# A hybrid decoder layer: gather ahead of the first query, maxima between transpositions, weights scaled and kept first, halves together, a new beginning

## The chip, the cores and the metric

The kernel runs on one core of a Trainium2 chip. The metric is device time in microseconds; before the change three runs took 1156.72 to 1158.54, with a median of 1157.56.

## The reference

One layer over 512 tokens of width 1024, in float32. `h` goes through one wide projection; its columns feed a differential attention and a chunked gated delta rule, both of 8 heads, whose outputs are merged by gates. Then come a gated MLP with a causal convolution and a gated per-layer embedding.

```
h = rmsnorm(x) ; qa, ka, va, qb, kb, vb, zb, bb, ab, gl = split(h @ w_in)
logits = qa_j . ka_j + bias[rel_bucket(q - k)],  causal;   w = softmax_0 - lam * softmax_1
oa = rmsnorm(w @ va) ; ob = rmsnorm(delta_rule(conv(qb, kb, vb), beta(bb), g(ab))) * silu(zb)
   (delta rule: chunks of 64, A = I + strict(k_beta k^T * decay), solved for every chunk)
x += (sig(g0) * (oa @ w_a) + sig(g1) * (ob @ w_b)) @ w_out
x += (silu(conv(h2 @ w_up)_g) * conv(h2 @ w_up)_v) @ w_down
x += sigmoid(h3 @ w_ple_gate) * (p @ w_ple_proj)
```

## The kernel before, in words

Everything is written out by hand: each engine has its own program, and semaphores join them. PE does nearly all the time weight products: a weight tile of 1024 x 128 (a chunk) is split into a high and a low part (`w_hi`, `w_lo`), and for each of its 8 blocks three products of 512 columns are made (high by high, low by high, high by low): one `step` of `gemm` (L567). ACT or POOL makes the high part, POOL the low one (L497). `Fill` hands out these steps, so that the other products of PE stand between counted steps, and the order on each engine is fixed by the order in the code. SP issues the loads.

The beginning (up to about 44 us): x is read in four tiles, ACT squares each (L1103) and makes its root, DVE scales it (L1623), PE transposes it (L611, L620), ACT takes the high part and DVE the low (L1639). Then come 24 products for the 16 gate columns (`ba`), and the eight key chunks. The T5 bias is made from a line of 384 distances (L616), written to memory, read back skewed (`slope`), reversed by products with a flip matrix (L646) and copied (L1645). The gates (L1663 to L1671) are summed by products (L634, L635). After each key chunk stand `key_products` (L662) and on DVE `lower` (L1790 to L1792).

The lead turn (about 91 to 150 us) inverts 16 lower triangles for all heads together, on DVE: `gather` (L1800, L1801), `scale_rows`, 31 substitutions of two instructions each (`substitute`, L1818 and L1820), `turn_back`. Head 0 of the attention is woven in: `prep` (L1683) makes normed queries and keys, PE makes `scores(h, i)` (L703), DVE `maxima(h, i)` adds the bias (L1713) and reduces (L1718), ACT `softmax` (L1158), DVE `combine` (L1728 to L1730) scales and subtracts, PE `turn_w` (L710) transposes, and ACT `keep_w` (L1164) copies the result to `wT`. Then follow eight turns: turn `h` does the delta rule of head `h` and the attention of head `a = h + 1`, a quarter (i = 0 to 3) at a time. In turns 0 to 3 the inverses are completed by halves: products of 64 x 64 (L790 and L801). After the turns come the merging, the MLP and the ple part.

The bias of a quarter is read on DVE with:

```
def bias_of(h, near):
    return bias[:, bass.ds(h, 1), 256 - near:256].rearrange("p a b -> p (a b)")
```

## Time and profile before

| what | value |
|---|---|
| three runs, median (range) | 1157.56 us (1156.72 to 1158.54) |
| profiled execution, own time | 1157.37 us |
| its span | 1155.6 us |
| granted TensorE clock over the span | 0.999 |
| PE busy | 1121.9 us, 97% |
| DVE / ACT / POOL busy | 57% / 48% / 55% |

The profiled execution lies 0.2 us below the median, and outside its span 1.8 us pass. A row of a timeline gives the start, the duration, the engine, the line of the kernel, the operation with output and inputs, and in brackets how long the engine had been idle and what ended that; "issue" means that nothing in the profile did. The durations of matmuls overlap their successors: the distance between starts is what one costs.

### The profile page before, as it was taken

Reading aid. Unit: us, or ns where it says so; the run is one execution under the profiler, and the core shown is the slowest. Engines: PE = TensorE matmul, PEld = TensorE weight load, DVE = VectorE, ACT = ScalarE, POOL = GpSimd, SP = SyncE. Lnnn points to the kernel's source line nnn. Section 1 sums busy time; section 2 is a strip of 40 time slices with the busy share of each in tenths; the row PEclk is TensorE's granted clock in tenths of the full one; section 3 lists DMA queues with packets and bytes.
Section 4 is the critical chain, followed back from the end, with each engine's and each line's share of the span. In section 5 each row is a group of like instructions: output and inputs, shape, how many; then the busy total and the mean of one; then the engine's idle time right before and its main releaser. Section 6 shows DMA issues by size and latency. Waiting matters only on the chain.

```text
span 1155.6 us, 16770 instructions
## 1 busy us (share of the span) xinstructions
PE 1121.9 (97%) x5498; PEld 898.1 (78%) x5498; DVE 659.6 (57%) x1043; ACT 550.9 (48%) x888; POOL 640.3 (55%) x769
## 2 busy tenths in 40 slices
PE   6999989999999999999999999999999999999998
PEld 4786667777777777667878888888888888888876
DVE  4567977767666776862213324576776515731644
ACT  4584657566565656551322124544444314433542
POOL 6476255646554564645456554576576744573452
PEclk9999999999999999999999999999999999999999
DMA  8255031331404123223223523233333432332223
GB/s 244 69 138 133 17 102 39 82 88 32 103 17 119 36 66 101 73 56 88 77 76 107 182 73 91 85 104 113 100 91 91 120 99 73 109 96 78 77 80 89
DMA packets 196636, 104.36 MB, mean 90 GB/s; under 512 B 3943, under 2 KB 195418, under 8 KB 196570
## 3 DMA queue, kind: packets, MB, share of 16 engines
q1 hardware_dynamic: 196188, 103.39, 32.1%
q8 instruction: 34, 0.56, 0.2%
q14 instruction: 33, 0.26, 0.1%
q10 hardware_dynamic: 381, 0.15, 0.0%
HBM read 101.40 MB, written 2.13 MB: 90 GB/s over the span
## 4 chain that ended last, share of the span: by engine, by line
PE 41%; POOL 25%; issue 23%; DVE 8%; ACT 3%; DMA 1%; POOLq 0%; SPq 0%; DVEq 0%; ACTq 0%
PE bank L567 30%; POOL w_lo L497 25%; PE bank L703 2%; PE bank L717 1%; DVE prod L1818 1%; DVE xs L1820 1%; PE bank L710 1%; PE bank L662 1%; DMA x_tok<-in_x 1%; PE bank L927 1%; DVE pr L1730 1%; DVE oa_lo L1986 0%; PE bank L914 0%; DVE pr L1729 0%; PE bank L924 0%
## 5 line engine op out<-in xcount | busy, mean ns | idle before, releaser
L497 POOL TENSOR_TENSOR w_lo<-w_raw,w_hi 128x256 fp32r<-128x256 f32 x692 | 556.5, 838 | 255.6 <-ACT w_hi L1080 249.8
L567 PE MATMUL bank<-hn_hi,w_hi 128*128 128x512 f32 x1000 | 407.7, 408 | 2.5 <-POOL w_lo L497 1.6
L567 PE MATMUL bank<-hn_hi,w_lo 128*128 128x512 f32 x1000 | 391.0, 391 | 0.0
L567 PE MATMUL bank<-hn_lo,w_hi 128*128 128x512 f32 x1000 | 390.4, 390 | 0.0
L567 PEld LDWEIGHTS bank<-hn_hi,w_hi 128*128 128x128 f32 x1000 | 189.0, 189 | 45.4 <-issue 10.6
L567 PEld LDWEIGHTS bank<-hn_hi,w_lo 128*128 128x128 f32 x1000 | 188.0, 188 | 40.3
L567 PEld LDWEIGHTS bank<-hn_lo,w_hi 128*128 128x128 f32 x1000 | 188.8, 189 | 34.2 <-issue 1.2
L512 POOL CAST w_hi<-w_raw 128x1024 fp32r<-128x1024 f32 x70 | 78.8, 1126 | 216.6 <-PE bank L567 125.6
L1080 ACT ACTIVATE w_hi<-w_raw 128x1024 fp32r<-128x1024 f32 x111 | 117.9, 1062 | 77.7 <-PE bank L567 69.8
L2111 DVE SCALAR_TENSOR_TENSOR u<-vr,pt,u 128x511 f32<-128x511 f32 x88 | 90.5, 1029 | 8.0 <-DVE u L2111 0.2
L567 PE MATMUL bank<-fa_hi,w_hi 128*128 128x512 f32 x176 | 68.5, 389 | 0.0
L567 PE MATMUL bank<-fa_lo,w_hi 128*128 128x512 f32 x176 | 68.5, 389 | 0.0
L567 PE MATMUL bank<-fa_hi,w_lo 128*128 128x512 f32 x176 | 68.5, 389 | 0.0
L2105 DVE TENSOR_TENSOR vr<-bank,rs 128x512 f32<-128x512 f32 x44 | 30.4, 692 | 64.9 <-PE bank L567 61.9
L1544 ACT ACTIVATE u<-vr,pt 128x512 f32<-128x512 f32 x44 | 35.9, 817 | 33.9 <-DVEq L2106 33.1
L1549 ACT ACTIVATE fa_hi<-tn 128x512 fp32r<-128x512 f32 x22 | 13.9, 633 | 67.7 <-DVE tn L2123 67.7
L2145 DVE TENSOR_TENSOR x<-x,bank 128x512 f32 x16 | 11.0, 688 | 61.2 <-PE bank L567 60.6
L1158 ACT ACTIVATE pr<-bank,ast 128x128 f32<-128x128 f32 (+3 forms) x64 | 33.9, 529 | 19.4 <-DVE ast L1718 15.9
L2041 DVE TENSOR_TENSOR sg<-sg,bank 128x512 f32<-128x512 f32 x8 | 5.5, 688 | 62.8 <-PE bank L567 62.8
L1494 ACT ACTIVATE sg<-bank 128x512 f32<-128x512 f32 x12 | 7.2, 599 | 66.3 <-PE bank L567 66.3
L567 PEld LDWEIGHTS bank<-fa_hi,w_lo 128*128 128x128 f32 x176 | 33.0, 188 | 6.9
L567 PEld LDWEIGHTS bank<-fa_hi,w_hi 128*128 128x128 f32 x176 | 33.0, 188 | 6.9
(313 smaller groups left out, 1645.0 us busy)
## 6 DMA issues: line engine op xcount, KB each, us to landing
w_raw<-in_w_in SPq DMA_DIRECT2D x73, 512.0 KB, 6.8
w_raw<-in_w_up SPq DMA_DIRECT2D x44, 512.0 KB, 3.7
w_raw<-in_w_down SPq DMA_DIRECT2D x16, 512.0 KB, 3.9
crow<-cum_rows_out SPq DMA_DIRECT2D x16, 256.0 KB, 5.8
w_raw<-in_w_br_a SPq DMA_DIRECT2D x8, 512.0 KB, 3.9
w_raw<-in_w_br_b SPq DMA_DIRECT2D x8, 512.0 KB, 3.9
w_raw<-in_w_out SPq DMA_DIRECT2D x8, 512.0 KB, 4.0
w_raw<-in_w_ple_gate SPq DMA_DIRECT2D x8, 512.0 KB, 4.1
```

The costliest lines, as they stand in the source:

```text
L497: ins = pool.tensor_tensor(wlo[c.slot][:, ks, :], raw[c.slot][:, ks, :], whi[c.slot][:, ks, :].bitcast(F32), ALU.subtract)
L512: pool.tensor_copy(whi[c.slot][:, :, :], raw[c.slot][:, :, :]).then_inc(high_ready, 1)
L567: mm = pe.matmul(acc, w[c.slot][:, i, :], xx[:, x0 + i, :], start=(i == 0 and n == 0), stop=last)
L662: mm = pe.matmul(tiles(b)[:, t, :], key(h)[:, s], key(h)[:, s], start=True, stop=True)
L703: mm = pe.matmul(bank[3 + j][:, 0:(i + 1) * P], qa[s, i * P:(i + 1) * P], ka[s, 0:(i + 1) * P], start=True, stop=True)
L710: mm = pe.transpose(bank[3][:, t * P:(t + 1) * P], pr[0][:, t * P:(t + 1) * P], ident)
L1080: done(nc.scalar.activation(whi[c.slot][:, :, :], raw[c.slot][:, :, :], ACT.Copy), high_ready, c.number + 1)
L1158: done(nc.scalar.activation(pr[j][:, 0:w], bank[3 + j][:, 0:w], ACT.Exp, bias=ast[:, 2 + j:3 + j], scale=-1.0, accum_out=ast[:, 4 + j:5 + j]),
L1544: done(nc.scalar.activation(u[:, :], v[:, :], ACT.Identity, bias=col(PA_FBIAS + q * KF, f), scale=col(PA_TAP[2] + q * KF, f)), "u_made", 2 ...
L1549: done(nc.scalar.activation(fa_hi[:, 8 * FFN_HALF[part] + pair, :], tn[:, :], ACT.Copy), "fa_hi", f + 1)
L2105: done(V.tensor_tensor(v[:, :], bank[c.bank][:, :], rs[:, :], ALU.mult), bank_free[c.bank], c.uses + 1)
L2111: link(V.scalar_tensor_tensor(out=u[:, back:], in0=v[:, 0:T - back], scalar=col(PA_TAP[j] + q * KF, f), in1=u[:, back:], op0=ALU.mult, op1 ...
```

## The change

Nothing that is computed changes. Beginning: five idle products of zeros before the first transposition and one after the last of tile 3; the second tile of x ahead of the constants; DVE squares tile 1; the gate columns are loaded alone, with high and low parts side by side in one weight, so that two products a block do, among the steps of key chunk 0; the line of distances is laid the other way round, and the skewed read lands in `bias` itself, read backwards by the adds; the gates' chain on DVE comes after the taps of key head 0. Lead turn: clearing and gather before the first query, substitutions 0 to 4 before the key of head 0, and the second transposition back (`turn_again`) after head 1's first maxima. Turns: `combine(a, 0)` ahead of `at_` and `qeg`, `keep_w(a, 0)` ahead of `ob_r`, the halves of two groups in one block (`halves`). Later: `low_b` spread, `ob_sum(7)` two steps on, first product pairs of the norms interleaved, one split of the ple weights ahead.

```diff
-    r = 255 - np.arange(LINE)
+    r = 255 - np.arange(LINE)[::-1]
...
             for t in range(NT):
                 sp.dma_start(x_tok[:, t, :], x[0, t * P:(t + 1) * P, :]).then_inc(sem(f"x_in{t}"), 16)
-                if t == 0:
-                    sp.dma_start(sq[:, :], consts[:, 0:C_HOT * P]).then_inc(sem("consts_in"), 16)
-            load(stream.ba.at(0), w_in0, COLS["ba"])
+                if t == 1:
+                    sp.dma_start(sq[:, :], consts[:, 0:C_HOT]).then_inc(sem("consts_in"), 16)
+            gate_cols = w_in0[:, COLS["ba"]:COLS["ba"] + 16].rearrange("(k p) n -> p k n", p=P)
+            sp.dma_start(raw[0][:, :, 0:16], gate_cols).then_inc(arrived[0], 16)
...
+            sp.wait_ge(sem("line_out"), 16)
+            skew = bass.AP(tensor=dram_line.tensor, offset=1, ap=[[1, P], [LINE, H], [1, 256]])
+            sp.dma_start(bias[:, :, :], skew).then_inc(sem("bias_in"), 16)
...
+            pool.wait_ge(arrived[0], 16)
+            pool.tensor_copy(whi[0][:, :, 0:16], raw[0][:, :, 0:16]).then_inc(high_ready, 1)
+            pool.wait_ge(high_ready, 1)
+            pool.tensor_tensor(whi[0][:, :, 16:32], raw[0][:, :, 0:16], whi[0][:, :, 0:16].bitcast(F32),
+                               ALU.subtract).then_inc(low_ready, 1)
...
+            def idle_product():
+
+                pe.matmul(bank[1][:, :], wT[:, 0, 0:P], wT[:, 0, :], start=True, stop=True)
+
+            pe.wait_ge(sem("eps_set"), 5)
+            for n in range(5):
+                idle_product()
             pe.wait_ge(sem("consts_in"), 16)
             for t in range(NT):
-                if t == NT - 1:
+                if t == 2:
...
-            pe.wait_ge(sem("lines_in"), 16 * 2)
-            pe.wait_ge(sem("eps_set"), 4)
-            pe.matmul(bank[6][0:H, 0:LINE], tab[:, :], hot[:, :], start=True, stop=True).then_inc(sem("line_mm"), 1)
+            idle_product()
...
-            run(gemm(stream.ba.at(0), hn_hi, hn_lo, ready=("h_split", 0)))
-            f = Fill(*[gemm(stream.keys.at(n), hn_hi, hn_lo) for n in range(H)],
+            def gate_products(i):
+
+                pe.wait_ge(low_ready, 1)
+                pe.wait_ge(sem("h_split"), i + 1)
+                for n, xx in enumerate((hn_hi, hn_lo)):
+                    mm = pe.matmul(bank[0][0:32, :], whi[0][:, i, 0:32], xx[:, i, :],
+                                   start=(i == 0 and n == 0), stop=(i == KD - 1 and n == 1))
+                if i == KD - 1:
+                    mm.then_inc(product_ready, 1)
+
+            f = Fill(gemm(stream.keys.at(0), hn_hi, hn_lo, ready=("h_split", 0)))
+            for i in range(3):
+                gate_products(i)
+            for i in range(KD):
+                f.step(1)
+                if i + 3 < KD:
+                    gate_products(i + 3)
+            f = Fill(*[gemm(stream.keys.at(n), hn_hi, hn_lo) for n in range(1, H)],
                      *[gemm(stream.first.at(n), hn_hi, hn_lo) for n in range(len(FIRST))])
             f.step(2)
             pe.wait_ge(sem("ba_gates"), 1)
             for t in range(NT):
-                mm = pe.transpose(bank[5][:, t * 16:t * 16 + 16], ba_sb[:, t * P:(t + 1) * P], ident[0:16, 0:16])
+                mm = pe.matmul(bank[5][:, t * 16:t * 16 + 16], ba_sb[:, t * P:(t + 1) * P], pick[0:32, :], start=True, stop=True)
             mm.then_inc(sem("ba_T"), 1)
-            f.step(6)
+            pe.wait_ge(sem("lines_in"), 16 * 2)
+            pe.wait_ge(sem("eps_set"), 4)
+            pe.matmul(bank[6][0:H, 0:LINE], tab[:, :], hot[:, :], start=True, stop=True).then_inc(sem("line_mm"), 1)
+            f.step(5)
...
-            f.step(2)
-            pe.wait_ge(sem("slope_in"), 16)
-            pe.wait_ge(sem("line_ready"), 1)
-            for n in range(H // 2):
-                if n >= 2:
-                    pe.wait_ge(sem("bias_ready"), n - 1)
-                pe.matmul(bank[6 + n % 2][:, :], flip, slope[:, 2 * n:2 * n + 2, :].rearrange("p a b -> p (a b)"),
-                          start=True, stop=True).then_inc(sem("bias_mm"), 1)
-            f.step(4)
+            f.step(1)
...
+            def halves(g):
+
...
+                for n in range(8):
+                    m = g * 8 + n
+                    at = slice(n * HEAD, (n + 1) * HEAD)
+                    if g < H // 2 - 1:
+                        low = pe.matmul(bank[(7, 5)[g % 2]][UP, at], lt6[LOW, m + 8, :], xf[LOW, m + 8, UP],
+                                        start=True, stop=True)
+                    high = pe.matmul(bank[(5, 7)[g % 2]][LOW, at], lt6[UP, m, :], xf[UP, m, UP], start=True, stop=True)
+                if g < H // 2 - 1:
+                    low.then_inc(sem("inverse_u"), 1)
+                high.then_inc(sem("inverse_x"), 1)
...
-                if h < H // 2:
+                if h < 2:
                     half_low(h)
+                elif h < H // 2:
+                    halves(h)
                 f.step(before[5])
                 if attention:
                     turn_w(a, 2)
-                if h < H // 2:
-                    half_high(h)
+                if h == 0:
+                    half_high(0)
+                if h == 1:
+                    halves(1)
...
-            f.step(1)
+            f.step(3)
...
-            for t in range(NT):
+            for n, (t, t0) in enumerate(((0, 0), (2, 1), (3, 3))):
                 act.wait_ge(sem(f"x_in{t}"), 16)
                 link(nc.scalar.activation(junk[:, :], x_tok[:, t, :], ACT.Square, accum_out=ss0[:, t:t + 1]))
-                link(nc.scalar.activation(lnx[:, t:t + 1], ss0[:, t:t + 1], ACT.Ln, bias=sm[:, 28:29], scale=1.0 / D))
-                done(nc.scalar.activation(rs0[:, t:t + 1], lnx[:, t:t + 1], ACT.Exp, scale=-0.5), "x_r", t + 1)
+                if t == 2:
+                    act.wait_ge(sem("x_sq"), 1)
+                these = slice(t0, t + 1)
+                link(nc.scalar.activation(lnx[:, these], ss0[:, these], ACT.Ln, bias=sm[:, 28:29], scale=1.0 / D))
+                done(nc.scalar.activation(rs0[:, these], lnx[:, these], ACT.Exp, scale=-0.5), "x_r", n + 1)
...
                     high_a(range(H - 1, H))
                 if attention:
                     softmax(a, 0)
-                if h > 0:
-                    ob_r(h - 1)
                 if h == 0:
+                    place_rows()
                     pair_copy(0)
                     pair_copy(1)
                 if attention:
                     keep_w(a, 0)
+                if h > 0:
+                    ob_r(h - 1)
                 gate_z(h, gate_at("zb"))
                 if attention:
                     first_tap(a, 0, at("qb"))
...
+                if stage == 1:
+                    high(stream.ple.at(3))
                 act.wait_ge(sem("n_sum"), stage + 1)
                 rsqrt(rs[:, :], bank[4][:, :], 1.0 / D, "n_r", stage + 1)
...
             def bias_of(h, near):
-                return bias[:, bass.ds(h, 1), 256 - near:256].rearrange("p a b -> p (a b)")
+                return bias[:, bass.ds(h, 1), near - 1::-1].rearrange("p a b -> p (a b)")
...
             def lead_turn(at):
 
+                substitute(0, 5)
                 prep(0, 1)
-                substitute(0, 3)
                 maxima(0, 0)
-                substitute(3, 5)
+                substitute(5, 7)
                 combine(0, 0)
-                substitute(5, 8)
+                substitute(7, 8)
                 maxima(0, 1)
                 substitute(8, 10)
                 combine(0, 1)
...
+                if h == 0:
+                    turn_again()
                 if h > 0 and halves_ob(h - 1):
                     low_ob(h - 1)
+                if attention:
+                    combine(a, 0)
                 dve.wait_ge(sem("qk"), h + 1)
                 dve.wait_ge(sem("dec"), h + 1)
                 done(V.tensor_tensor(flat(at_), bank[6][:, :], flat(dec), ALU.mult), "qk_read", h + 1)
+                if not attention:
+                    low_a(range(5, 7))
                 dve.wait_ge(sem("eg"), h + 1)
                 done(V.tensor_tensor(flat(qeg), qb[:, :], flat(eg), ALU.mult), "qeg", h + 1)
-                if attention:
-                    combine(a, 0)
-                else:
-                    low_a(range(5, 7))
                 if h > 0:
...
+            steps(conv(0, 1, stream.keys.at(0)))
+            dve.wait_ge(sem("ba_T"), 1)
...
+            dve.wait_ge(sem("line_mm"), 1)
+            done(V.tensor_copy(line[:, :], bank[6][0:H, 0:LINE]), "line_ready", 1)
...
+            link(V.memset(xs[:, :, :], 0.0))
+            gather()
             prep(0, 0)
-            gather()
             scale_rows()
+            dve.wait_ge(sem("bias_in"), 16)
             LINKS = {}
             lead_turn(place(stream.lead, TURN))
```

PE at the beginning of its program, before: transpositions of x and of the parameters (`prow`), the line product (L616), and the first products of the gate columns.

```order
L611 MATMUL bank<-sq,x_tok 128x128 x18
L605 MATMUL bank<-sq,prow 128x124
L606 MATMUL bank<-sq,prow 128x88
L607 MATMUL bank<-sq,prow 128x88
L611 MATMUL bank<-sq,x_tok 128x128 x6
L616 MATMUL bank<-hot,tab 8x384
L620 MATMUL bank<-sq,x_tok 128x128 x8
L567 MATMUL bank<-hn_hi,w_hi 128x512
```

The same place after, where L611 is the idle product and L641 a gate product:

```order
L611 MATMUL bank<-wT 128x512 x5
L626 MATMUL bank<-sq,x_tok 128x128 x12
L620 MATMUL bank<-sq,prow 128x124
L621 MATMUL bank<-sq,prow 128x88
L622 MATMUL bank<-sq,prow 128x88
L626 MATMUL bank<-sq,x_tok 128x128 x12
L611 MATMUL bank<-wT 128x512
L633 MATMUL bank<-sq,x_tok 128x128 x8
L641 MATMUL bank<-hn_hi,w_hi 32x512
L641 MATMUL bank<-hn_lo,w_hi 32x512
```

The line product has left this place, and the parameters' transpositions come a tile sooner.

DVE from the first query of the lead turn on, before:

```order
L1683 SCALAR_TENSOR_TENSOR qa<-qa_raw,sm,sqr 128x512
L1800 STREAM_TRANSPOSE li<-dd 128x1024
L1801 STREAM_TRANSPOSE ksum<-li 128x32
L1802 MEMSET xs 128x1024
L1807 TENSOR_TENSOR kz<-kz,gates 128x32
L1809 STREAM_TRANSPOSE kzb<-kz 128x32
L1810 COPY xs<-kzb 128x32
L1811 TENSOR_TENSOR li<-li,kzb 128x1024
L1683 SCALAR_TENSOR_TENSOR ka<-ka_raw,pt,sqr 128x512
```

The same place after (lines 2075, 1837 and 1838 are the clearing and the gather, 1720 a prep):

```order
L2075 MEMSET xs 128x1024
L1837 STREAM_TRANSPOSE li<-dd 128x1024
L1838 STREAM_TRANSPOSE ksum<-li 128x32
L1720 SCALAR_TENSOR_TENSOR qa<-qa_raw,sm,sqr 128x512
L1843 TENSOR_TENSOR kz<-kz,gates 128x32
L1845 STREAM_TRANSPOSE kzb<-kz 128x32
L1846 COPY xs<-kzb 128x32
L1847 TENSOR_TENSOR li<-li,kzb 128x1024
L1854 TENSOR_TENSOR prod<-li,xs 128x31
```

Gather and clearing moved ahead of the query; five pairs of L1854 and L1856 now stand before the key's prep.

DVE early in a turn (of turns 1 to 6), before:

```order
L1704 TENSOR_TENSOR ob_low<-sqo,o_high 128x512
L1897 TENSOR_TENSOR at_<-bank,dec 128x512
L1899 TENSOR_TENSOR qeg<-qb,eg 128x512
L1728 RECIPROCAL ast<-ast 128x2
L1729 TENSOR_SCALAR pr<-pr,ast,sm 128x128
L1730 SCALAR_TENSOR_TENSOR pr<-pr,ast 128x128
```

And after, under the lines of the changed kernel:

```order
L1741 TENSOR_TENSOR ob_low<-sqo,o_high 128x512
L1765 RECIPROCAL ast<-ast 128x2
L1766 TENSOR_SCALAR pr<-pr,ast,sm 128x128
L1767 SCALAR_TENSOR_TENSOR pr<-pr,ast 128x128
L1939 TENSOR_TENSOR at_<-bank,dec 128x512
L1943 TENSOR_TENSOR qeg<-qb,eg 128x512
```

The three instructions of `combine` moved past `at_` and `qeg`.

## Rows read from the trace of the kernel before

**Rows 1.** The page, part 1: busy time of each engine, share, instructions.
```profile
PE 1121.9 (97%) x5498; PEld 898.1 (78%) x5498; DVE 659.6 (57%) x1043; ACT 550.9 (48%) x888; POOL 640.3 (55%) x769
```

**Rows 2.** PE's waits over the span: released by, total us, times, longest.
```profile
PE bank L611 <- DVE x_tok L1623: 9.8, 3, 9.2
PE bank L710 <- DVE pr L1730: 9.3, 11, 2.5
PE bank L703 <- ACT wT L1164: 2.5, 5, 0.7
PE bank L567 <- POOL w_lo L497: 1.6, 1, 1.6
...
PE bank L567 <- DVE oa_lo L1986: 1.1, 1, 1.1
...
PE bank L739 <- DVE sqo L1972: 0.8, 1, 0.8
```

**Rows 3.** Windows, PE: stretch, its length, busy (matmuls), PEclk, DMA share, GB/s.
```profile
20.00:22.56 2.56, 2.56 (x7) 1.00 0.34 86
23.06:27.82 4.76, 4.76 (x22) 1.00 1.09 308
91.20:161.50 70.30, 63.37 (x396) 1.00 0.26 67
35.82:39.64 3.82, 3.29 (x9) 1.00 0.21 44
```

**Rows 4.** Timeline of DVE, 0 to 40 us.
```profile
13.80 1.10 DVE L1623 TENSOR_SCALAR x_tok<-x_tok,sm 128x1024 f32<-128x1024 f32 x1 [0.99 <-ACT sm L1105]
...
31.21 0.66 DVE L1671 SCALAR_TENSOR_TENSOR gates<-gates,sm 128x32 f32<-128x32 f32 x1
...
35.00 1.53 DVE L1744 SCALAR_TENSOR_TENSOR o_b<-bank,pt,o_b 128x511 f32<-128x511 f32 x2
```

**Rows 5.** Timeline of PE, 0 to 45 us.
```profile
32.48 0.30 PE L634 MATMUL bank<-gates,sq 128*128 128x32 f32 x2
```

**Rows 6.** Timeline of DVE, 86 to 162 us.
```profile
90.01 0.42 DVE L1790 TENSOR_TENSOR lt<-bank,dec 64x256 f32<-64x256 f32 x1 [1.05 <-PE bank L662]
...
94.37 0.75 DVE L1683 SCALAR_TENSOR_TENSOR qa<-qa_raw,sm,sqr 128x512 f32<-128x512 f32 x1 [3.17 <-issue]
95.16 2.07 DVE L1800 STREAM_TRANSPOSE li<-dd 128x1024 f32<-128x1024 f32 x1
...
97.78 0.91 DVE L1802 MEMSET xs<- 128x1024 f32 x1 [0.28 <-DVE ksum L1801]
...
116.78 1.30 DVE L1730 SCALAR_TENSOR_TENSOR pr<-pr,ast 128x256 f32<-128x256 f32 x1
...
156.99 0.69 DVE L1897 TENSOR_TENSOR at_<-bank,dec 128x512 f32<-128x512 f32 x1
157.72 0.92 DVE L1899 TENSOR_TENSOR qeg<-qb,eg 128x512 f32<-128x512 f32 x1
```

**Rows 7.** Timeline of all engines, 263 to 276 us (turn 2).
```profile
265.16 0.69 ACT L1240 ACTIVATE sqo<-bank,sm 128x512 f32<-128x512 f32 x1 [2.91 <-PE bank L736]
...
272.58 0.84 DVE L1730 SCALAR_TENSOR_TENSOR pr<-pr,ast 128x256 f32<-128x256 f32 x1
...
273.47 0.20 PEld L710 LDWEIGHTS bank<-sq,pr 128*128 128x128 f32 x2 [0.27 <-DVE pr L1730]
```

**Rows 8.** Timeline of PE at 154.3 us; then L790's group, 173.5 to 176.
```profile
154.34 0.21 PE L763 MATMUL bank<-dd 32*32 32x32 f32 x1
...
L790 PE MATMUL bank<-o_a,lt x16: 218/218/267, 173.9 to 174.9; 64*64 64x64 f32 x16
```

**Rows 9.** Windows: length; busy of PE, PEld, DVE, ACT, POOL; clock, DMA.
```profile
101.98:105.94 3.96, 3.94 (x19) 3.23 (x20) 3.76 (x6) 0.00 (x0) 3.74 (x5) 1.00 0.48 132
145.70:151.50 5.80, 4.96 (x24) 3.73 (x23) 5.25 (x17) 0.78 (x2) 0.00 (x0) 1.00 0.61 159
```

**Rows 10.** Line L1713's group: count, ns min/median/max, forms.
```profile
L1713 DVE TENSOR_TENSOR bank<-bank,bias x64: 289/423/433, 105.9 to 485.4; 128x256 f32<-128x256 f32 x48, 128x128 f32<-128x128 f32 x16
```

195 lines of the change are left out of this document (101 added, 94 removed).

## The prediction

> **What bounds the kernel now.** I read the busy line first [rows 1]: PE is busy 1121.9 of 1155.6 us, so only about 34 us are not PE work, and a change gains either by taking work off PE or by closing one of its waits. The table of PE's waits [rows 2] says where these are: 9.2 us before the first transposition, 9.3 us in eleven waits for the scaled weights of L1730, 2.5 us in five waits for `wT`, 1.6 once for a POOL split, and single waits of 1.1 and 0.8. The windows [rows 3] give the price of a product and the place of the waits: from 23.06 to 27.82 us 21 matmuls of 512 columns start in 4.76 us, 0.227 each, the pitch of 2.4 GHz; from 20.00 to 22.56 six start in 2.56, 0.427 each, the pitch of 1.2 GHz, although the granted clock of both stretches is printed as 1.00. A gemm step (three products) is thus 0.68 us. From 91.20 to 161.50 PE is busy 63.37 of 70.30: the lead turn alone holds 6.9 us of idle time. The profiled execution took 1157.37, the median shown is 1157.56; the sum is made against 1157.37 and 0.2 is added at the end.
>
> **The new beginning.** (a) The last tile of x is scaled at 13.80 and ends 14.90, after 0.99 of waiting for ACT, which squares all four tiles one after another [rows 4]. DVE now squares one, and Ln and Exp of two tiles are one pair: tile 3 should be ready one square and a pair earlier. I take 1.6 us (0.5 to 2.5: the row's own wait, and that wait with the 1.10 of the scaling and the copies of pt behind it). (b) Six idle products go ahead of and among the transpositions, in time in which PE waits. If they have the clock up when the dense stream begins, the seven slow starts there (19.4 to 22.56) cost 0.227 and not 0.427: 1.4 us. I take 0.8 (0 to 1.4), since there are gaps between the pieces. (c) The gate columns took 24 products, now 16 of the same 512 columns: 8 x 0.227 = 1.8. (d) The flip products with their wait fill the window from 35.82 to 39.64 [rows 3]: 3.8 gone; DVE's four copies with them. (e) The line product and the turned gate columns now stand inside the dense stream: -0.7 (384 columns, two passes of 0.17 to 0.34). (f) DVE's taps of key head 0 (three; 1.53 for two [rows 4], so 2.3 us) now run ahead of the gate chain, whose last value was ready at 31.87 for products that PE issued at 32.48 [rows 4, 5]. One step less stands on PE before them, but the line product more. Of 2.3 about 0.9 is covered by the time in which the turned columns are still awaited, 0.6 by the old slack: -0.85 (0 to -1.5); with 0.3 of a wait that remains ahead of key products 2: -1.1. Sum of the beginning: 1.6 + 0.8 + 1.8 + 3.8 - 0.7 - 1.1 = **6.2** (3.5 to 8.5). The bias now lands by DMA straight in its place; its first reader is the lead turn's first add, tens of us later, so I price it at 0; if it were late, DVE would stand at the wait before the lead turn, and PE at scores (0,0).
>
> **The lead turn** is a DVE chain [rows 6]. Before 94.37 DVE sits idle 3.17 us; from there to the weights scaled by 118.08 (116.78 + 1.30) it is nearly without a gap, and PE waits for it. Now xs is cleared (0.91, and 0.28 idle ahead) and the gather made (2.07, and its short sum of some 0.25) before `qa`, in that idle time: 3.5 leaves the chain, and 0.2 of it sticks out of the idle time. The same substitutions lie in it as before up to 118. At head 1's first block the products at_ (0.69) and qeg (0.92) now come after the scaling of the weights: 1.65 more, with the steps between them. Against it: the chain starts with the last `lower` (90.01, which waited 1.05 for the key products), and those stand two gemm steps later on PE: -1.36. 3.5 - 0.2 + 1.65 - 1.36 = 3.6; less 0.3, since `wT` of (1,0) now stands behind two placing copies on ACT: **3.3** (0 to 5). The new wait is that of scores (0,0): `ka` now comes behind five substitutions, so PE waits there some 3 us and no more at the two later places, where 2.5 and 1.5 were lost. Queued behind it on PE are only gemm products, which nobody awaits.
>
> **Turns 1 to 6.** In each turn PE waits twice early: for L1730's weights of (a,0), and then for `wT`, which ACT copies behind the squares of ob (in turn 2 at 265.16, two of some 0.66) [rows 7]. Both waits are addressed: the scaling goes ahead of at_ and qeg, and `keep_w` ahead of `ob_r`. By the table [rows 2] that is up to the rest of L1730's 9.3 (less 2.5, 1.5 and 2.1 of the lead turn) and all of the 2.5, some 5.7 us. But the next transposition (a,1) starts at 273.47, and its scaling ends at 273.42 (272.58 + 0.84): 0.05 of slack. The chain to it begins with the ob root and gate_z on ACT, which `keep_w` now pushes back by 0.3, and with at_ and qeg on DVE. So I expect the wait to move from (a,0) and `wT` to (a,1): only 0.15 a turn stays, **0.9** (0.5 to 6).
>
> **Halves.** A block of 64 x 64 products is 16 records of PE, started from 173.9 to 174.9 [rows 8], about 0.93 us; eight blocks (four low, four high) stand in turns 0 to 3. Two pairs of blocks are now interleaved, low from the lower rows and high from the upper. The 32 x 32 products of L763 and L761 are such a pair in this kernel: L763's first starts at 154.34, in the same hundredth as its partner of L761. So 2 x 0.93 = **1.9** (0 to 1.9).
>
> **End of the turns and of the kernel.** The last low parts of oa come before qeg: 0.7 of the 1.1. ob_sum stands two steps later: the 0.8. low_b spread evenly: 0.1. The ple weights' split that PE awaited 1.6 us: its ACT half now comes ahead of the norm's root and the table load, so POOL can begin more than 2 us earlier: 1.3 of 1.6, the rest left to its own split queue (0 to 1.6). The interleaving of the two first products of each norm and the later gather meet no wait in the table: 0. Together **2.9**.
>
> Sum: 6.2 + 3.3 + 0.9 + 1.9 + 2.9 = 15.2, so 1157.4 - 15.2 + 0.2 = 1142.4; I forecast **1142.0**, since the two largest open terms, turns and lead, have more room above than below.
>
> **The rivals.**
> *The turns' waits go for good* (0.14). If (a,1) has more slack than its 0.05 shows, because its chain starts from scores (a,1) which now come earlier too (they stood behind `wT`), the 5.7 comes whole: 4.8 more, 1137.2. For it: those scores do start earlier. Against: softmax (a,1) on ACT waits for gate_z first.
> *The lead gain is given back* (0.10). The first six instructions of the substitution (31, 60 and 87 elements, twice each) take 3.76 us of DVE, 0.63 each, while POOL is busy 3.74 of 3.96; at the other end of it 17 instructions, all but three of them 31 to 175 elements, take 5.25, 0.31 each, and POOL does nothing [rows 9]. So DVE's work costs twice as much or more beside POOL's splits of weights. If gather, clearing and five substitutions now meet more of these splits, the chain grows by 3 us and the lead turn gives nothing: 1145.3. The Trainium skill says as much (SBUF — State Buffer, SBUF: two separate sides): a DVE instruction with two SBUF inputs and a GpSimd instruction that reads SBUF lock each other out for a whole instruction. The two windows agree with it. It changes the chance of this case and not its price.
> *The clock or the start does not come* (0.06). The idle products delay nothing but the clock is at half again by the dense stream, and tile 3 is bound by its transfer: 2.4 less, 1144.4.
> *The bias read backwards is dear: slower* (0.03). The adds of L1713 are 64, 48 of 0.423 and 16 of some 0.29, about 25 us [rows 10]; no row shows an operand read backwards. Equal price is nearest: operation, shapes and buffers are those of this row; less than that nothing suggests. Two adds in each of two chains a turn are just in time, with the lead turn some 10 us; if one costs 2.5 times as much, 15 us come onto the path and all gain is gone; at three times it is 20 us, some 1162. If all 25 us were on the path, 1.6 times would do.
> *The reordering does nothing and some new wait (gate chain, bias, key rows) eats the start* (0.03): 1156 to 1158, the same.
>
> **How the numbers follow.** The forecast, 1142.0, has 0.64. Its own range is 1138.5 to 1145. The range, to hold 8 in 10, takes in the full gain in the turns and the lead turn's loss with the start's: 1135.5 to 1148. Faster by over 0.2% (2.3 us, about what a measurement can tell from no change) 0.94, same 0.03, slower 0.03.
>
> **What would show it.** PE: no rows of flip; 16 gate products; the first 512-column product of the stream at about 17.8 and its pitch 0.227 at once; one new wait at scores (0,0) near 3 us and none at the next two transpositions; in turns 2 to 6 the wait named L1730 now before the two-piece transposition; halves interleaved at 7 ns; no POOL wait by the end. The adds with the bias: median 0.42. Wrong would make it above all an add over 0.6 us, half clock beyond the first step, or a second wait after scores (0,0).

## The result, and the profile after

The changed kernel takes 1150.59 us (median of seven runs, 1148.81 to 1153.19) against 1156.8 for the kernel before beside it: ratio 0.9943, 95% interval 0.9931 to 0.9955. Faster, by 6.2 us, but the forecast was 1142.0 and its range ended at 1148.0, 2.6 us below the measured time. The profiled execution took 1150.32, its span 1148.4, with a granted clock of 0.994 (before: 0.999). That 0.999 is an exception: the 49 undisturbed executions of the kernel before that ran beside the experiments have 0.994 to 0.998, 0.996 on average, and the seven of the changed kernel 0.993 to 0.995. So the kernel before loses some clock too in most executions, and the changed one more.

PE's waits after, in the columns of [rows 2]:

```profile
PE bank L734 <- DVE pr L1767: 6.3, 9, 1.7
PE bank L727 <- DVE ka L1720: 4.6, 2, 4.5
PE bank L611 <- DVE wT L1683: 2.5, 1, 2.5
...
PE bank L727 <- ACT wT L1218: 0.5, 1, 0.5
PE bank L575 <- POOL w_lo L500: 0.4, 1, 0.4
```

The 9.3 us in front of L710 became 6.3 in front of L734, the 2.5 for `wT` 0.5, the POOL split's 1.6 is 0.4. The 9.2 at the beginning became 2.5 only because idle products now fill the rest. New is 4.5 us in one piece for the first key. The beginning on PE (timeline; x counts records):

```profile
9.83 0.82 PE L626 MATMUL bank<-sq,x_tok 128*128 128x128 f32 x6
...
15.31 1.44 PE L633 MATMUL bank<-sq,x_tok 128*128 128x128 f32 x8 [0.33 <-DVE hn_lo L1702]
16.51 0.48 PE L641 MATMUL bank<-hn_hi,w_hi 128*32 128x512 f32 x1
16.83 0.39 PE L641 MATMUL bank<-hn_lo,w_hi 128*32 128x512 f32 x1
...
27.46 1.06 PE L658 MATMUL bank<-sq,ba_sb 32*128 32x16 f32 x8
28.45 0.81 PE L662 MATMUL bank<-hot,tab 33*8 33x384 f32 x2
...
32.87 0.41 PE L666 MATMUL bank<-gates,sq 128*128 128x32 f32 x2
```

The dense stream (products of 512 columns without a gap) starts at 16.51, and at full clock (0.23 us from start to start from 16.83 on); before, at 19.43, with half clock until 22.56. The sums of the gates at 32.87 wait for nothing. Then the lead turn, PE first, then DVE:

```profile
93.22 0.39 PE L575 MATMUL bank<-hn_hi,w_lo 128*128 128x512 f32 x1
98.06 0.80 PE L727 MATMUL bank<-ka,qa 64*128 64x128 f32 x4 [4.45 <-DVE ka L1720]
98.79 0.79 PE L575 MATMUL bank<-hn_hi,w_hi 128*128 128x512 f32 x1
99.39 0.63 PE L575 MATMUL bank<-hn_lo,w_hi 128*128 128x512 f32 x1
99.81 0.63 PE L575 MATMUL bank<-hn_hi,w_lo 128*128 128x512 f32 x1
...
103.65 0.56 PE L575 MATMUL bank<-hn_hi,w_lo 128*128 128x512 f32 x1
104.05 0.40 PE L575 MATMUL bank<-hn_hi,w_hi 128*128 128x512 f32 x1
104.28 0.39 PE L575 MATMUL bank<-hn_lo,w_hi 128*128 128x512 f32 x1
```

```profile
84.16 0.91 DVE L2075 MEMSET xs<- 128x1024 f32 x1 [0.28 <-DVE dd L1829]
85.10 2.06 DVE L1837 STREAM_TRANSPOSE li<-dd 128x1024 f32<-128x1024 f32 x1
...
87.47 1.00 DVE L1720 SCALAR_TENSOR_TENSOR qa<-qa_raw,sm,sqr 128x512 f32<-128x512 f32 x1
...
94.24 0.80 DVE L1854 TENSOR_TENSOR prod<-li,xs 128x112 f32<-128x112 f32 x1
...
97.26 0.75 DVE L1720 SCALAR_TENSOR_TENSOR ka<-ka_raw,pt,sqr 128x512 f32<-128x512 f32 x1
98.98 0.50 DVE L1750 TENSOR_TENSOR bank<-bank,bias 128x128 f32<-128x128 f32 x2 [0.97 <-PE bank L727]
...
107.15 0.77 DVE L1750 TENSOR_TENSOR bank<-bank,bias 128x256 f32<-128x256 f32 x2 [3.93 <-PE bank L727]
```

The last line matters as much as the wait on PE: scores (0,1) stand behind the six slow gemm steps, and DVE stood idle 3.93 us for them. In the kernel before, the add of (0,1) at 112.65 waited for nothing.

Behind the wait products start 0.43 us apart (99.39 to 99.81) until 104: 12 products of 512 columns, with the scores ahead of them. From the scores' start to that of the 13th product 5.99 us pass (98.06 to 104.05), in the kernel before 3.29 (102.00 to 105.29), so half clock costs 2.7 us here. The windows say the same: PEclk 0.50 from 98.06 (columns of [rows 9]).

```profile
98.06:101.50 3.44, 3.44 (x10) 2.66 (x11) 2.31 (x8) 0.92 (x4) 0.00 (x0) 0.50 0.56 155
101.50:105.00 3.50, 3.50 (x12) 2.77 (x11) 1.58 (x5) 0.00 (x0) 0.00 (x0) 0.64 0.00 0
105.00:108.00 3.00, 3.00 (x15) 1.94 (x14) 0.82 (x3) 0.96 (x2) 1.39 (x2) 1.00 0.02 5
```

In x8, the second trace of the same kernel, the wait is as long (4.46) and the half clock half as long: PEclk 0.75 in both of the first two windows.

To see where the 6.2 us come from, subtract, product by product of L567 (L575 after; the gate products left out), the start in this trace from the start in the one of before. The place is the time before:

| place in the kernel before, us | PE is ahead by, us |
|---|---|
| 26 (first key product) | 8.49 |
| 52 | 9.45 |
| 84 | 9.61 |
| 101.5 (last product ahead of scores (0,0)) | 8.33 |
| 106 | 1.24 |
| 121 (behind the two old waits) | 5.50 |
| 165 | 4.65 |
| 197 | 4.56 |
| 464 (end of turn 6) | 8.08 |
| 555 | 8.73 |
| 751 | 7.52 |
| 900 | 7.54 |
| 1092 | 6.23 |
| 1108 | 7.30 |

At 52 and 84 the kernel before has made one group of key products (about 1 us) that the changed kernel makes two steps later, so these rows flatter the change by as much; at 101.5 and behind it both have made the same. So the beginning gave 8.3 us, more than forecast; from 101.5 to 165 us, the lead turn and the first steps of turn 0, 3.7 us of it were lost; and between 555 and 1092 us, where the waits are those of before, 2.5 us leak away, 1.2 of them by 751, none from there to 900, and 1.3 behind.

### The profile page after: what moved, and what is told of

Its sections match the earlier page's. It is cut to its first block, busy times and chain, and to the rows that moved or that the text cites. A ratio compares the mean times of both kernels' runs of the same rounds, so it can differ in the third digit from the quotient of the medians.

```text
span 1148.4 us, 16753 instructions
## 1 busy us (share of the span) xinstructions
PE 1124.0 (98%) x5498; PEld 895.3 (78%) x5498; DVE 661.8 (58%) x1042; ACT 549.0 (48%) x884; POOL 633.3 (55%) x766
## 4 chain that ended last, share of the span: by engine, by line
PE 39%; POOL 25%; issue 23%; DVE 7%; ACT 5%; DMA 1%; POOLq 0%; SPq 0%; DVEq 0%; ACTq 0%
PE bank L575 28%; POOL w_lo L500 25%; PE bank L727 2%; PE bank L741 1%; ACT pr L1212 1%; DVE xs L1856 1%; PE bank L734 1%; DVE prod L1854 1%; DVE pr L1767 1%; PE bank L686 1%; PE bank L972 1%; DVE pr L1766 1%; DMA x_tok<-in_x 1%; ACT silu L1223 1%; PE bank L969 0%
## 5 line engine op out<-in xcount | busy, mean ns | idle before, releaser
L500 POOL TENSOR_TENSOR w_lo<-w_raw,w_hi 128x256 fp32r<-128x256 f32 x688 | 550.2, 832 | 256.6 <-ACT w_hi L1128 251.0
L575 PE MATMUL bank<-hn_hi,w_hi 128*128 128x512 f32 x992 | 405.1, 408 | 1.3 <-DVE o_a L2033 1.0
L575 PE MATMUL bank<-hn_hi,w_lo 128*128 128x512 f32 x992 | 388.7, 392 | 0.0
L575 PE MATMUL bank<-hn_lo,w_hi 128*128 128x512 f32 x992 | 387.9, 391 | 0.0
L575 PEld LDWEIGHTS bank<-hn_hi,w_hi 128*128 128x128 f32 x992 | 187.7, 189 | 45.7 <-issue 9.0
L575 PEld LDWEIGHTS bank<-hn_hi,w_lo 128*128 128x128 f32 x992 | 186.9, 188 | 40.7
L575 PEld LDWEIGHTS bank<-hn_lo,w_hi 128*128 128x128 f32 x992 | 187.6, 189 | 34.2 <-issue 1.0
L575 PE MATMUL bank<-fa_hi,w_hi 128*128 128x512 f32 x176 | 69.4, 394 | 0.0
L575 PE MATMUL bank<-fa_hi,w_lo 128*128 128x512 f32 x176 | 69.0, 392 | 0.0
L575 PE MATMUL bank<-fa_lo,w_hi 128*128 128x512 f32 x176 | 68.3, 388 | 0.0
L1218 ACT ACTIVATE wT<-bank 128x128 f32<-128x128 f32 (+3 forms) x32 | 14.0, 438 | 59.9 <-PE bank L734 59.8
L575 PEld LDWEIGHTS bank<-fa_hi,w_lo 128*128 128x128 f32 x176 | 33.0, 188 | 7.7
```

Of the source, the lines that this page charges most:

```text
L500: ins = pool.tensor_tensor(wlo[c.slot][:, ks, :], raw[c.slot][:, ks, :], whi[c.slot][:, ks, :].bitcast(F32), ALU.subtract)
L575: mm = pe.matmul(acc, w[c.slot][:, i, :], xx[:, x0 + i, :], start=(i == 0 and n == 0), stop=last)
L1218: done(nc.scalar.activation(wT[:, 0:i + 1, i * P:(i + 1) * P], tiles(3)[:, 0:i + 1, :], ACT.Copy), "a_wT", h * 4 + (i + 1))
```

## The experiments

All are edits of the changed kernel unless said otherwise, and ratios are to the kernel before on the same chip. The changed kernel once more, beside x5 to x7:

> The changed kernel once more, as the reference for the three kernels beside it and for the four of the first round, since chips differ: ratio to the kernel before 0.9943 as first measured, 0.9931 to 0.9955. If it comes out lower, the gains read from the first four runs shrink by as much.

1149.95 us, ratio 0.9934 (0.9919 to 0.9949). So its place is 0.993 to 0.994, and (an estimate from these two and the widths of the intervals) differences under 0.0015 between my ratios are not told apart by times alone.

**The key first** (x1), lead_turn of DVE:

```diff
-                substitute(0, 5)
                 prep(0, 1)
+                substitute(0, 3)
                 maxima(0, 0)
-                substitute(5, 7)
+                substitute(3, 5)
                 combine(0, 0)
-                substitute(7, 8)
+                substitute(5, 8)
```

> The changed kernel with one part of the lead turn undone: prep(0,1), the first key, stands again ahead of the substitutions (prep, 0 to 2, maxima, 3 and 4, combine, 5 to 7), gather and clearing stay early. Theory A (one long wait lets TensorE's clock fall): the changed kernel's trace has a single wait of 4.45 us at scores (0,0) and behind it a granted clock of 0.50 for some 5.5 us, which costs about 2.7 us of pitch (13 products at 0.43 instead of 0.227); with the key early the waiting is spread over scores (0,0) and two transpositions, none over 2.5 us, and the clock stays at 1.00: about 2.5 to 3.5 us faster than the changed kernel, some 1147.5. Theory B (the substitutions beside POOL's splits are what lengthens the DVE chain): the same work stands beside the same splits, so the time stays at 1150.6 within 1 us.

1148.08, ratio 0.9908 (0.9893 to 0.9923). PE gains 0.6 us of lead from 101.5 to 147 us, where the changed kernel loses 2.9 and, in its second trace (x8), 1.8. The clock still falls a little, behind the 2.2 us wait at the first transposition:

```profile
101.00:104.00 3.00, 2.53 (x8) 1.44 (x8) 2.42 (x8) 0.95 (x2) 0.64 (x1) 0.57 0.05 15
104.00:108.00 4.00, 4.00 (x17) 3.11 (x16) 3.36 (x7) 1.14 (x5) 3.52 (x5) 0.90 0.02 4
```

**The wait split** (x2), on PE:

```diff
-                f.step(1)
+                f.step(4)
                 scores(0, 0)
-                f.step(6)
+                f.step(3)
```

> The changed kernel with DVE's order untouched; on PE three of the six gemm steps between scores (0,0) and the first transposition stand ahead of scores (0,0) instead. Theory A (clock): the 4.45 us wait becomes about 2.4 us, and a second one of about the same length may come at the transposition (0,0); the waiting in all is not less, but the granted clock stays at 1.00 and 2 to 3 us come back: about 1148. Theory B (DVE chain, or the waiting itself): the sum of waits decides, no change: 1150.6. If a fall of the clock needs no single long wait, the 0.50 stretch stays.

1148.48, 0.9914 (0.9898 to 0.9929): waits of 2.7 and 1.8 us, and PEclk below 1.00 only between 99 and 105 (0.88, then 0.56). PE loses 0.4 us of lead from 101.5 to 147. Theory B, that DVE's chain alone sets the time, doesn't hold: DVE's order and the time from its last `lower` to the key (14.4 us, 14.1 in the changed kernel) are as they were. But waits and clock changed together, so I came back to it with idle products (x13, x17, below).

**place_rows back** (x3), on ACT:

```diff
                 prep_v(1, at("va"))
+                place_rows()
...
                 if h == 0:
-                    place_rows()
                     pair_copy(0)
```

> The changed kernel with place_rows again at the end of ACT's lead turn, ahead of softmax (1,0). In the changed kernel PE waits 1.69 us for the weights of (1,0) and 0.52 for wT, and the granted clock is 0.50 from 156 to 158. Theory A: softmax (1,0) then starts up to 2 us later behind the two copies (turned_back is only ready at 148.35), the weights come about 1.7 us later, pair products start a little earlier; 1 to 2 us slower than the changed kernel, 1151.6 to 1152.6. Theory B (place_rows between softmax and keep_w delays wT and so starts the fall of the clock): 1 to 1.5 us faster, 1149.3.

1150.34, 0.9925 (0.9912 to 0.9939). Neither: not told from the changed kernel, and PE is 4.7 us ahead at 165 us as in the changed one (4.7 and 4.9). The clock falls at this place all the same (PEclk 0.74 from 155 to 161.5).

**The lead part undone** (x4: the diff of x1 and x3, the later substitutions, `turn_again` back in `turn_back`, the steps around `pair_low`, and on DVE):

```diff
-            link(V.memset(xs[:, :, :], 0.0))
-            gather()
             prep(0, 0)
+            gather()
+            link(V.memset(xs[:, :, :], 0.0))
```

> The changed kernel with the whole lead part undone: gather and clearing after the first query, all substitutions, both transpositions back, place_rows and the two low pair blocks in the order of before; the new beginning, the turns' order, the halves and the end stay. By my prediction the lead part was worth 3.3 us of gain, so this would be 1153.9. By the trace (8.55 us ahead at 94 us, 5.36 at 121, 4.52 at 165) the lead part costs 3 to 4 us: this would then be 1146.5 to 1148. If the loss comes from the new beginning (everything on PE 9 us earlier against DVE's chain), it stays at 1150.6.

1151.42, 0.9941 (0.9928 to 0.9955). The experiment doesn't settle it: it had left one line of the change in, ACT's `key_norms` ahead of `prep_qk(0, 1)`, and with a late gather this makes a wait that neither kernel has:

```profile
PE bank L734 <- DVE pr L1767: 4.0, 2, 2.2
PE bank L698 <- ACT sqr L1169: 3.5, 1, 3.5
```

With that line undone too (x16):

```diff
-            key_norms()
             prep_qk(0, 1, stream.first.at(1))
+            key_norms()
```

> As x4 (whole lead part undone), and ACT's key_norms again behind prep_qk(0,1). By my prediction the lead part gives 3.3 us, so this would be 3.3 us slower than the changed kernel (ratio 0.997). By what x1 showed (the part works once the key is early: 3.5 us better than the changed kernel), the old order should lie 3.3 us above x1, that is where the changed kernel is: 0.994. If instead the old order did as well as x1, 0.991, the moved gather is worth nothing under the new beginning. One wait of over 3 us at the transpositions should not come; PE should wait about 2.5 and 1.5 there as before.

1149.25, 0.9929 (0.9916 to 0.9943): as fast as the changed kernel. Its first key is late as well, and its clock falls behind it (waits of the lead turn, then two windows):

```profile
PE bank L727 <- DVE ka L1720: 3.6, 2, 2.8
PE bank L734 <- DVE pr L1767: 1.7, 1, 1.7
```

```profile
91.00:98.00 7.00, 4.24 (x19) 2.88 (x17) 6.42 (x9) 2.69 (x6) 5.41 (x7) 0.91 0.39 105
98.00:103.00 5.00, 5.00 (x15) 3.80 (x12) 4.55 (x16) 0.92 (x4) 1.37 (x3) 0.50 0.37 105
```

So under the new beginning the old order gets a wait at scores (0,0) too. It does not come from lost idle time: DVE stands idle 3.19 us ahead of the query here, 3.17 in the kernel before.

```profile
88.50 1.47 DVE L1720 SCALAR_TENSOR_TENSOR qa<-qa_raw,sm,sqr 128x512 f32<-128x512 f32 x1 [3.19 <-issue]
```

Relative to PE's last product ahead of the scores, the key is ready 2.7 us later than before: 1.3 because PE makes the last key products, with which DVE's chain starts, two gemm steps nearer to the scores, and 1.4 because DVE's chain from there to the key takes 12.1 us and not 10.7 (the query 1.47 us and not 0.75, the scaling of `li` 2.10 and not 1.21, unchanged instructions both). The lead part as changed is worth nothing against it; with the key first it is worth 2 us by the traces (from 101.5 to 147 us x16 loses 1.3, x1 gains 0.6).

**The operands' place** (x5). The change cut the buffer of constants from 768 to 656 columns, and every buffer behind it moved by 448 bytes a partition.

```diff
-        sq = sb("sq", [P, C_HOT])
+        sq = sb("sq", [P, 6 * P])
...
-                    sp.dma_start(sq[:, :], consts[:, 0:C_HOT]).then_inc(sem("consts_in"), 16)
+                    sp.dma_start(sq[:, 0:C_HOT], consts[:, 0:C_HOT]).then_inc(sem("consts_in"), 16)
```

> The changed kernel with one difference: the buffer of constants, which the change cut from 768 to 656 columns, is allocated with 768 again and its last 112 columns are not used, so that all buffers behind it stand 448 bytes a partition further, as before. In the trace of the changed kernel the gain of PE's products shrinks evenly by about 2.6 us after 555 us (8.60 at 555, 7.39 at 751, 6.1 at 1092), because products whose moving operand is oa, ob or fa start every 229 to 230 ns on average instead of 226.7. Theory A (the place of the operands in SBUF sets that pitch): these products go back to 226.7 and the time falls by about 2.5 us. Theory B (the place of the instructions in PE's program, or the DMA traffic): nothing changes, time as the changed kernel within 0.5 us.

1147.6, 0.9909 (0.9894 to 0.9925), 2.35 us below x8 on the same chip. PE's lead stands at 8.61 us at 555 and 8.51 at 1092. Groups of the down products from 760 to 1090 us (busy, mean ns), first the changed kernel, then x5:

```profile
L575 PE MATMUL bank<-fa_hi,w_hi 128*128 128x512 f32 x176 | 69.4, 394 | 0.0
L575 PE MATMUL bank<-fa_hi,w_lo 128*128 128x512 f32 x176 | 69.0, 392 | 0.0
L575 PE MATMUL bank<-fa_lo,w_hi 128*128 128x512 f32 x176 | 68.3, 388 | 0.0
```

```profile
L575 PE MATMUL bank<-fa_hi,w_hi 128*128 128x512 f32 x176 | 68.5, 389 | 0.0
L575 PE MATMUL bank<-fa_lo,w_hi 128*128 128x512 f32 x176 | 68.5, 389 | 0.0
L575 PE MATMUL bank<-fa_hi,w_lo 128*128 128x512 f32 x176 | 68.5, 389 | 0.0
```

The counter-test puts the fault into the kernel before (x11, an unused buffer), and x12 gives the constants 704 columns:

```diff
         sq = sb("sq", [P, C_HOT * P])
+        sb("shift", [P, 16])
```

```diff
-        sq = sb("sq", [P, C_HOT])
+        sq = sb("sq", [P, C_HOT + 48])
```

> The kernel before with one addition: an unused buffer of 16 columns (64 bytes a partition) behind the constants, so that all buffers behind stand, modulo 512 bytes, where they stand in the changed kernel. Theory A (the operands' place in SBUF sets the pitch): products with oa, ob and fa as moving operand start every 229 to 230 ns on average after 560 us, and the time rises by 2.4 to 2.6 us, ratio 1.0022. Theory B (only the exact layout of the changed kernel does it): within 0.5 us of the kernel before.

> The changed kernel with 704 columns for the constants, so that the buffers behind stand 256 bytes from where a multiple of 512 would put them. If a place on a multiple of 256 bytes is enough, the products of fa take 389 ns in the profile's duration as with 768 columns and the time is 2.4 us below the changed kernel; if it must be 512, the means stay at 392 to 394 and so does the time.

x11: 1160.57, ratio 1.0025 (1.0014 to 1.0035); its three groups of fa take 394, 392 and 388 ns. x12: 1148.34, 0.9921 (0.9904 to 0.9937), and 389 ns in all three. So a place 256 bytes from the old one does no harm, and one 64 bytes from it, modulo 512, does, in either kernel (448 bytes below is 64 above modulo 512). x12's time alone would not show it; the pitch does.

**The turns' order undone** (x7), for turns 1 and up; on ACT `ob_r(h - 1)` stands ahead of `keep_w(a, 0)` again, and on DVE:

```diff
-                if attention:
+                if attention and h == 0:
                     combine(a, 0)
...
                 done(V.tensor_tensor(flat(qeg), qb[:, :], flat(eg), ALU.mult), "qeg", h + 1)
+                if attention and h > 0:
+                    combine(a, 0)
```

**The halves undone** (x10; ACT's copies at their old places as well) and **no idle products** (x9):

```diff
-                if h < 2:
+                if h < H // 2:
                     half_low(h)
-                elif h < H // 2:
-                    halves(h)
...
-                if h == 0:
-                    half_high(0)
-                if h == 1:
-                    halves(1)
+                if h < H // 2:
+                    half_high(h)
```

```diff
-            for n in range(5):
-                idle_product()
...
-            idle_product()
```

> The changed kernel with the order inside turns 1 to 7 as before: on DVE the scaling of (a,0) after at_ and qeg, on ACT the root of ob ahead of keep_w. Head 1's turn, the lead turn, the start, the halves and the end stay. My prediction gave the turns' order 0.9 us (the wait moves to the second transposition); its rival 5.7. From the trace: between 165 and 464 us PE's lead over the kernel before grows from 4.5 to 8.0, of which the halves should be 1.9, so the turns' order 1.6. By that this kernel is 1.6 us slower than the changed one; by the prediction 0.9; by the rival 5.7.

> The changed kernel with the halves as before: four low and four high blocks, each alone, and ACT's copies at their old places. By the prediction two blocks of 0.93 us stop being hidden: 1.9 us slower than the changed kernel. If pairs do not overlap or the turns' chains set the time, 0 to 0.5.

> The changed kernel without the six idle products at the beginning. In its trace the dense stream starts at 16.51 us at full clock. My prediction gave the idle products 0.8 us (0 to 1.4), by the clock of the first dense products alone. The trace shows transpositions of 6 in 0.82 to 0.87 us instead of 1.51 to 1.54, so more may hang on them: without them I expect the transpositions at half clock again, the dense stream at about 17.8 and six or seven products at 0.43: 2 to 2.7 us slower than the changed kernel, ratio 0.996. By the prediction's size 0.8 slower. A rival: the idle products delay the first transposition (they end at 10.0, tile 0 is scaled earlier), and without them the start is not later at all.

x7: 1152.6, 0.996 (0.9946 to 0.9975), 2.65 us above x8: five waits for `wT`, 2.5 us in all, are back, and those for the scaled weights are 5.3 instead of 6.4; its trace loses 1.8 us on x8's from 197 to 555. x10: 1153.57, 0.9967 (0.9955 to 0.998), about 3 us slower than the changed kernel; in the trace PE's lead falls behind that of the changed kernel by 2.5 us from 197 to 464, and by 1.0 between 165 and 197, a step that x1 and x14 show as well and that I don't put down to the halves. x9: 1150.12, 0.9935 (0.9919 to 0.9952), where 2 to 2.7 us more were expected: the idle products are worth nothing that can be measured. Without them the first transpositions take 1.51 us a tile and those of tile 2 already 0.82; the dense stream starts at 17.49, at full clock too.

**PE kept busy in its wait** (x13, x17): six, then four idle products into a free bank ahead of scores (0,0).

```diff
                 f.step(1)
+                for n in range(4):
+                    pe.matmul(bank[4][:, :], wT[:, 0, 0:P], wT[:, 0, :], start=True, stop=True)
                 scores(0, 0)
```

> The changed kernel with six idle products (float32, 512 columns of zeros, into a bank that is free) on PE ahead of scores (0,0), in the time in which PE waits for the key. Each should take two passes of some 0.37 us at full clock, 4.5 us in all, as long as the wait of 4.45. The key comes no sooner and nothing on the other engines moves. Theory A (the fall of the granted clock behind the wait costs the 3 us): the clock stays at 1.00 from 98 to 104 us, PE gains 2.5 to 3 us there and keeps them: about 1147.5, ratio 0.991. Theory B (the wait itself, or what DVE does in it, is the cost): no gain, or a loss where the idle products run over: 1150.1 to 1151.

> As x13 with four idle products, some 3.5 us at full clock, ending before the key comes; about 1 us of waiting should be left. If the granted clock stays at 1.00 behind it, all of the fall's price comes back: 2.5 to 3 us against the changed kernel, ratio 0.991. If the clock falls all the same, as the changed kernel, 0.9938.

x13: 1148.42, 0.9925 (0.9911 to 0.9938): its twelve passes ran from 94.80 to 100.04, past the key. x17: 1148.14, 0.9921 (0.9907 to 0.9934), with 1.31 us of wait left. In both the clock holds; x17:

```profile
98.06:101.50 3.44, 2.58 (x13) 2.10 (x14) 2.60 (x9) 0.89 (x4) 0.00 (x0) 1.00 0.55 155
101.50:105.00 3.50, 3.50 (x18) 2.43 (x16) 2.06 (x7) 0.67 (x3) 0.32 (x1) 1.00 0.00 0
```

From 101.5 to 147 us x17 loses 0.5 us of lead instead of 2.9 and 1.8: 1.3 to 2.4 us are the price of the fall itself. By times alone (0.9921 against 0.9934 and 0.9943) this is at the edge of the intervals; the granted clocks of the executions agree with it (0.997 or 0.998 in all five of x17, 0.993 to 0.996 in the twelve of the changed kernel).

**Together**: x6 (768 columns and the split wait), x14 (768 and six idle products), x15 (768 and the key first).

> The 768-column buffer and the split wait (three gemm steps moved ahead of scores (0,0)) together. If both theories hold, the two gains add: about 2.5 and 3 us, so some 5.5 us faster than the changed kernel on the same chip, ratio to the kernel before about 0.989. If the pitch has another cause, only the 3 us of the split wait: ratio 0.9915.

> The same six idle products with the 768-column buffer. If clock and place are two separate causes, both gains stand side by side: about 5 us below the changed kernel, ratio 0.989, some 1145.

> The first key ahead of the substitutions, with the 768-column buffer. The gains of the two experiments were 3.5 and 2.4 us; added, ratio 0.9885, some 1144.5, about as fast as the split wait with the same buffer (0.9893). This is what my forecast of 1142.0 lacks least of: 2 us would stay open, for the second fall of the clock at the weights of (1,0).

x6: 1145.19, 0.9893 (0.9874 to 0.9913). x15: 1144.96, 0.9893 (0.9878 to 0.9908). x14: 1146.49, 0.9904 (0.989 to 0.9919). The price of the late key with its clock fall and that of the place are separate: together they add within the intervals. x15 beats both kernels, by 12.5 us the one before.

**What no experiment took away.** Every trace of a changed kernel has a second fall of the clock between 150 and 162 us, behind waits for the weights of (1,0) and for `wT` (1.7 and 0.5 us in the changed kernel). The changed kernel, then x12:

```profile
154.00:158.00 4.00, 3.48 (x14) 2.25 (x14) 2.49 (x6) 3.71 (x7) 3.92 (x6) 0.65 0.00 0
```

```profile
156.00:162.00 6.00, 6.00 (x18) 4.42 (x16) 3.33 (x8) 3.42 (x8) 5.92 (x9) 0.54 0.34 89
```

From 147 to 197 us PE loses 0.2 us of lead in x8, 0.9 in the first trace of the same kernel, 2.3 in x12 and 3.3 in x14. I take most of this to go by the execution and not by the edit, though no run shows it apart: neither x12 nor x14 touches this place, and x14's trace is of the slowest of its five executions (1148.69, the others down to 1144.77). So two single traces can differ by up to some 3 us behind 147 us whatever was changed.

## Why the prediction was wrong

**The step that failed is the lead turn's** ("3.3 (0 to 5)", with "PE waits there some 3 us and no more" and "only gemm products, which nobody awaits"). From 101.5 to 165 us PE lost 3.7 us of lead where I had it gain 3.3. That is 7.0 of the 7.9 us by which forecast and trace differ. In the trace's own terms: 8.33 (beginning) - 3.68 (lead turn to 165) + 3.43 (turns with halves) + 0.65 (end of the turns) - 2.50 (555 to 1092) + 1.07 (ple split) = 7.3, against 6.2 + 3.3 + 2.8 + 1.6 + 0 + 1.3 = 15.2.

What I had right: the gather found its idle time. DVE's last `lower` ends at 83.88 and the query starts at 87.47, 3.6 us later; before it was 3.2. So 0.4 us stick out, where I had 0.2.

What I had wrong is the path behind it:

- The key comes too late for PE. PE's last product ahead of scores (0,0) starts 8.3 us sooner (93.22, before 101.55), the key is ready 3.9 sooner (98.01, before 101.94). Of the 4.4 between, 1.0 come from the key products that stand nearer to the scores. The other 3.4 are DVE's way from the last `lower` to the key, 14.1 us and not 10.7: gather and clearing are out of it (3.6), but the five substitutions ahead of the key take 6.3. I took the moved gather for a gain of the whole chain and named the wait of 3 us, but gave it no price.
- The gemm products behind the wait are awaited. Scores (0,1) stand behind them, and DVE idled 3.93 us for these. The chain was no longer DVE's alone. It was 28.7 us from the last `lower` to the scaled weights of (0,1) (83.88 to 112.57) and 26.9 before (91.20 to 118.08), 1.8 longer where I had it 3.3 shorter.
- Behind the wait 12 products ran at 1.2 GHz, 2.7 us in this trace. The idle products of x17 put the price at 1.3 to 2.4.

x1, which only puts the key ahead again, gains 0.6 us to 147 instead of losing 2.9, and is 3 to 4 us faster by its ratio. x16 shows that a loss comes with the old order too (2.3 by 165): the new beginning moves the key products and with it where DVE's work falls beside POOL's. The two terms were not independent, and I added them. Why unchanged instructions of DVE took longer there was not tested by itself.

**The second, of which I had no term**, is the operands' place: 2.4 us, taken off by x5 and put into the old kernel by x11 (2.6). It was a term left at nothing without a reason. The diff shows the buffer's size; I read it as memory alone.

The other terms came near, not always for my reasons. *Beginning* 6.2: measured 8.3, and 7.0 to 8.3 at 101.5 us over the traces of kernels with it (x4 left out). Term (a), tile 3 ready sooner, is 1.7 in the trace above (its transpositions start at 13.25, before at 14.96), 0.8 in x8 and 0.3 in x13, so 1.6 was high. But from there to the dense stream 3.26 us pass in all of these, 4.47 before, because the line product (1.4) is gone from this place and the last transpositions run at full clock: 1.2 that I had no term for. Under-sized was (b): all 1.4 of slow pitch is gone, not 0.8, though not by the idle products, as x9 shows; and (f), -1.1, did not come. The cost of (e) was under-sized: the turned gate columns are eight records in 1.06 us now, so with the line it is -1.4 and not -0.7. With (c) and (d) that makes 1.7 + 1.2 + 1.4 + 1.8 + 3.8 - 1.4 = 8.5 for this trace (lead 8.3) and 7.1 for x13 (7.0). *Turns* 0.9: 2.65 by x7's time, 1.8 by its trace. The wait moved as forecast to the second transposition (0.5 us in each of turns 2 to 5), but is shorter than the two it replaces (0.78 together in turns 2 to 4, 0.65 in turn 5); I take this to be because scores (a,1) no longer stand behind `wT`, which is what the first rival said; it came by less than half. *Halves* 1.9: 2.5 by the trace, some 3 by x10's time. *End of the turns* 1.6: 0.65 from 464 to 555 us, 1.2 in x8. *The ple split* 1.3: 1.07. The reversed bias costs nothing: L1750's 64 adds have the same 289, 423 and 433 ns as in [rows 10].

Of the rivals, "the lead gain is given back" named the right place and nearly the size, but its reason made up only about 1 us of it. The ten instructions of the first five substitutions took 5.95 us where they took 4.91: the first six 3.07 and not 3.76 [rows 9], but the next four 2.88 and not 1.15. Those four had run with POOL idle and now run beside its splits; the window of all ten in the changed kernel, then that of the last four in the kernel before:

```profile
90.96:97.22 6.26, 2.65 (x12) 1.83 (x10) 5.95 (x10) 1.90 (x3) 5.19 (x7) 1.00 0.30 84
```

```profile
107.00:108.25 1.25, 0.00 (x0) 0.00 (x0) 1.15 (x4) 0.92 (x4) 0.00 (x0) 1.00 0.93 246
```

In x17 these ten take the same 5.96 us as in the changed kernel and the clock holds, and in x1 they take 4.90. So part of what x1 gains over x17 (1.1 us of lead) can be this. The rival on the clock looked for its fall at the beginning, not behind a wait which the change itself makes. The Trainium skill would have pointed there (TensorE: Matmul & The Clock Gate, HAM oscillation — how this bites in real kernels): idle gaps in a stream of products can put the clock back, and the trace agrees (PEclk 0.50 behind the 4.45 us). Which gaps do it, these runs don't tell (below).

## What to carry to other kernels

Where a change moves the start of a chain on another engine and also reorders that chain, work out anew when each engine arrives at each place where they meet, and follow the path on beyond the first wait: here scores (0,1) stood behind products that nobody seemed to await. What is moved ahead of a key result (five substitutions, 6.3 us) counts in full, however well the rest is hidden. One wait of 4.45 us cost more here than the two of 2.7 and 1.8 us in x2; look at the granted clock behind each, and in more than one trace. After any change of a buffer's size, compare the mean duration of one untouched group of products: 394 and 389 ns told here of 2.4 us.

## What the runs showed of the hardware

A wait of 2.46 us left the clock at 2.4 GHz in the kernel before (PEclk 1.00 from 105.5 to 112.5). In x11, which has the same order, a wait of 2.48 us in the same place was followed by 0.54 (108.5 to 112):

```profile
108.50:112.00 3.50, 3.50 (x10) 1.95 (x10) 3.29 (x9) 0.78 (x2) 2.46 (x3) 0.54 0.00 0
```

One of 4.45 was followed by 1.2 GHz for nearly 6 us in one trace of the changed kernel and for some 3.4 in the other, and one of 2.2 in x1 for some 3 us (0.57 from 101 to 104). Four idle products in the wait left 1.31 us of it, and the clock held (x17). So the length of a wait alone does not decide it, and these runs don't say what does. And float32r products of 512 columns whose moving operand (oa, ob or fa) stands 448 bytes below or 64 above its old place in SBUF start every 228.9 to 229.3 ns on average instead of 226.7. The up products from 745 to 900 us, whose operand hn lies in front of the buffer that shrank, keep 226.7. The weight buffers lie in front of it too and did not move, so it is the moving operand's place that counts. In x12, whose buffers stand 256 bytes below their old place, oa, ob and fa keep 226.7 too. Why is not settled.
